# A hybrid encoder layer on eight cores: value projection token-major, ki read once, new order and buffers

## The edit

The stream is now made of slots. A split unit is four slots of 512 columns each, with four hi/lo pairs in flight, and a plain unit is one slot. ki and key 0 come first, a quarter each in turn, in the order of x's chunks; then the values of heads 0 to 3, a row tile of 512 columns at a time between the units of the index queries and the queries; then the halo, the gates and the mixers between keys 1 to 7 and the values of heads 4 to 7. Values are computed token-major: x's tiles are stationary, the 512 columns of four heads move, and the four banks are four blocks of 128 tokens, so no transposition follows. ki's 64 columns are read once and a small matmul folds them onto both halves. The halo units are plain: the own tokens as in other units, and 32 early tokens in four matmuls, each in a quarter of TensorE. x has its own buffers; weights have nine, two more over the key tiles after the last logits, and eight over x, which open one by one during the last values. The banks are given out by a table, and many small steps are placed anew.

```diff
+    def row(kind, n):
+        return [("rows", kind, n, q) for q in range(QUARTERS)]
+
+    slots = [s for pair in zip(row("ki", 0), row("k", 0)) for s in pair]
+    values = [[("vals", g, k // QUARTERS, k % QUARTERS) for k in range(KT)] for g in range(GROUPS_V)]
+    light = steps(("idx", 0), KH) + steps(("q", 0), KH)
+    for heavy, unit in zip(values[0], light):
+        slots += [heavy, unit]
+    light = steps(("halo", 0), KH) + steps(("halo", 1), KH // 2)
+    for name in (("gate", 0), ("pool", 0), ("gate", 1), ("pool", 1), ("gate", 2), ("conv", 0),
+                 ("gate", 3), ("conv", 1), ("gate", 4), ("gate", 5)):
+        light += steps(name, KH if name[0] == "gate" else PW // P // 2)
+    heavy = [s for h in range(1, HEADS) for s in row("k", h)] + values[1]
+    done = 0
+    for n, h in enumerate(heavy):
+        until = -(-(n + 1) * len(light) // len(heavy))
+        slots += light[done:until] + [h]
...
+PARTS = 4
+LEAD = 6
 X_CHUNKS = KT // 4
-LOADS = [("unit", 0), ("x", 0), ("x", 1), ("unit", 1), ("x", 2), ("x", 3)] + [("unit", u) for u in range(2, NU)]
-RAWS, MORE_RAWS = 6, 8
-
-
-def ring():
-
-    free = [(-1.0, b) for b in range(RAWS)] + [(LAST_ROWS + 0.5, b) for b in range(RAWS, RAWS + MORE_RAWS)]
-    held, count, out = {}, {}, []
-    for kind, i in LOADS:
-        free.sort()
-        _, b = free.pop(0)
-        out.append((b, count.get(b, 0), held.get(b)))
-        count[b] = count.get(b, 0) + 1
-        held[b] = (kind, i)
-        free.append((-0.5 + 0.01 * i if kind == "x" else float(i), b))
-    return out
...
-ACC = 3
-PARTS = 3
...
-    at(act, -1, ("own_square", 0), ("all_hi", 0), ("all_square", 0), ("all_hi", 1), ("own_root", 0),
-       ("all_square", 1), ("all_hi", 2), ("all_hi", 3), ("all_square", 2), ("all_square", 3))
-    at(pe, -1, ("own_sum", 0))
-    at(dve, -1, ("own_gain", 0), ("own_sums", 0), ("own_mean", 0), ("all_lo", 0), ("own_factor", 0),
-       ("all_lo", 1), ("all_lo", 2), ("all_lo", 3), ("all_add", 0))
-
-    for piece in range(2 * len(SPLITS)):
-        when = max(SPLITS[piece // 2] - 2, SPLITS[(piece - PARTS) // 2] if piece >= PARTS else -1)
+    at(act, -1, ("split_hi", 0), ("all_hi", 0), ("split_hi", 1), ("split_hi", 2), ("split_hi", 3), ("all_hi", 1))
+    at(dve, -1, ("split_lo", 0), ("all_lo", 0), ("split_lo", 1), ("split_lo", 2), ("split_lo", 3), ("all_lo", 1))
+    for u in range(X_PIECES - PARTS):
+        at(act, u, ("split_hi", PARTS + u))
+        at(dve, u, ("split_lo", PARTS + u))
...
+            at(act, u, ("all_hi", 2 + u // 2))
+            at(dve, u, ("all_lo", 2 + u // 2))
+    at(act, 3, ("own_square", 0))
...
+    for c in range(X_CHUNKS):
+        at(act, 4 + c, ("all_square", c))
+        if c:
+            at(dve, 5 + c, ("all_add", c))
...
+LOADS = [("unit", 0), ("x", 0), ("unit", 1), ("x", 1), ("x", 2), ("x", 3), ("own", 0), ("cst", 0)]
+LOADS += [("unit", u) for u in range(2, NU)]
+RAWS, KEY_RAWS, X_RAWS = 9, 2, KT // 2
+
+
+def ring():
+
+    free = [(-1.0, b, None) for b in range(RAWS)]
+    free += [(LOGITS_AT + 1.0, RAWS + b, ("keys", 0)) for b in range(KEY_RAWS)]
+    free += [(VALUE_AT[1, 2 * i + 1] + 0.0, RAWS + KEY_RAWS + i, ("values", 2 * i + 1)) for i in range(X_RAWS)]
+    count, out = {}, {}
+    for load in LOADS:
+        if load[0] != "unit":
+            continue
+        free.sort(key=lambda f: f[:2])
+        _, b, before = free.pop(0)
+        out[load] = (b, count.get(b, 0), before)
+        count[b] = count.get(b, 0) + 1
+        unit = UNITS[load[1]]
+        if unit[0] == "cols":
+            free.append((float(SLOTS.index(unit)), b, load))
+        else:
+            free.append((HEAVY[LAST_PIECE[unit]] - LEAD + 1.0, b, load))
+    return out
...
+            def ki_fold(_):
+                o = claim(("ki_fold", 0))
+                await_taken(pe, ("ki", 0))
+                pe.matmul(o, fold_both[0:IDX_DIM, :], kiT[0:IDX_DIM, :], start=True, stop=True).then_inc(small_made, 1)
 
...
-            def halo_columns(name, i, s, piece):
-                for tokens, part in ((own_hi, w_hi), (own_hi, w_lo), (own_lo, w_hi)):
-                    for j in range(PIECE // S):
...
+                if name[0] == "halo":
+                    for j in range(4):
+                        k = 2 * i + j // 2 if name[1] == 0 else 4 * i + j
+                        mm = pe.matmul(bank_of(("early", name[1]))[EARLY * j:EARLY * j + EARLY, :], own[:, k, 0:EARLY],
+                                       block_of[:, S * j:S * j + S], start=i == 0, stop=i == units - 1)
+                mm.then_inc(used, 1)
+
...
+                    k, c = 4 * q + j, slice(IDX_DIM * j, IDX_DIM * j + IDX_DIM)
+                    pe.wait_ge(all_lo_done, k + 1)
+                    pe.matmul(o[0:IDX_DIM, :], w_hi[n % PARTS][:, c], all_hi[k][:], start=k == 0, stop=False)
+                    pe.matmul(o[0:IDX_DIM, :], w_hi[n % PARTS][:, c], all_lo[k][:], start=False, stop=False)
+                    mm = pe.matmul(o[0:IDX_DIM, :], w_lo[n % PARTS][:, c], all_hi[k][:], start=False, stop=k == KT - 1)
                 return mm
...
+            def row_quarter(slot):
+                n, (_, kind, h, q) = PIECE_AT[slot], SLOTS[slot]
+                o = claim((kind, h)) if q == 0 else bank_of((kind, h))
+                pe.wait_ge(lo_done, n + 1)
+                if kind == "ki":
+                    mm = ki_quarter(n, o, q)
                     mm.then_inc(used, 1)
-
...
+                for j in range(4):
+                    k = 4 * q + j
+                    wh = w_hi[n % PARTS][:, P * j:P * j + P]
+                    wl = w_lo[n % PARTS][:, P * j:P * j + P]
+                    pe.matmul(o, wh, all_hi[k][:], start=k == 0, stop=False)
+                    pe.matmul(o, wh, all_lo[k][:], start=False, stop=False)
+                    mm = pe.matmul(o, wl, all_hi[k][:], start=False, stop=k == KT - 1)
+                mm.then_inc(used, 1)
+
+            def value_step(slot):
+                n, (_, g, i, q) = PIECE_AT[slot], SLOTS[slot]
+                k = QUARTERS * i + q
+                pe.wait_ge(lo_done, n + 1)
+                wh, wl = w_hi[n % PARTS][:], w_lo[n % PARTS][:]
+                for b in range(KB):
+                    o = claim(("v", g, b)) if k == 0 else bank_of(("v", g, b))
+                    hi, lo = all_hi[k][:, P * b:P * b + P], all_lo[k][:, P * b:P * b + P]
+                    pe.matmul(o, hi, wh, start=k == 0, stop=False)
+                    pe.matmul(o, lo, wh, start=False, stop=False)
+                    mm = pe.matmul(o, hi, wl, start=False, stop=k == KT - 1)
+                mm.then_inc(used, 1)
...
             def split_lo(piece):
-                u, s = SPLITS[piece // 2], piece % 2
+                slot = SLOTS[HEAVY[piece]]
+                unit, q = unit_of(slot), slot[3]
                 dve.wait_ge(hi_done, piece + 1)
-                dve.tensor_tensor(w_lo[piece % PARTS][:], raw_of(("unit", u))[:, s, :],
-                                  w_hi[piece % PARTS][:].bitcast(F32), ALU.subtract).then_inc(lo_done, 1)
+                n = width_of(unit)
+                dve.tensor_tensor(w_lo[piece % PARTS][:, 0:n], raw_of(unit)[:, n * q:n * q + n],
+                                  w_hi[piece % PARTS][:, 0:n].bitcast(F32), ALU.subtract).then_inc(lo_done, 1)
...
             def ki_scale(_):
                 step = ("ki", 0)
...
-                dve.sem_inc(ki_ready, 1)
+                await_slot(dve, ROW_END[step])
+                dve.tensor_tensor(kiT[0:IDX_DIM, :], r_row[0:IDX_DIM, :], bank_of(step)[0:IDX_DIM, :],
+                                  ALU.mult).then_inc(taken(step), 1)
...
-            def v_copy(h):
-                step = ("v_turn", h)
-                await_small(dve, step)
-                if h >= 4:
-                    await_small(dve, ("weigh", h // 2 - 2))
-                dve.tensor_copy(v_n[h % 4][:].rearrange("p b c -> p (b c)"), bank_of(step)).then_inc(taken(step), 1)
+            def v_take(i):
+                g, b = i
+                await_slot(dve, VALUE_END[g])
+                if g == 0:
+                    await_small(dve, ("all_sum", 0))
+                else:
+                    await_small(dve, ("weigh", 1))
+                dve.tensor_copy(v_n[b][:], bank_of(("v", g, b))).then_inc(taken(("v", g, b)), 1)
```

More of the change, by code:

```diff
@@ L45 @@
 NG = FF // GC
+QUARTERS = UNIT // S
+GROUPS_V = AW // S
 C_G1 = 0
-C_ONE = C_G1 + KT
-C_HEAD = C_ONE + P
-C_G2 = C_HEAD
+C_HEAD = C_G1 + KT
+C_ONE = C_HEAD
+C_G2 = C_ONE + P
 C_PS = C_G2 + KT
@@ L68, in steps @@
         return [("cols", name, i, n) for i in range(n)]
[L70 to L75, removed]
@@ L88, in stream @@
     for h in range(2):
-        units += steps(("ff2", h), FF // P // 2)
-    return units
-UNITS = stream()
-NU = len(UNITS)
[L95 to L104, removed]
@@ L129 @@
-RING = {load: place for load, place in zip(LOADS, ring())}
-ACC = 3
-PARTS = 3
[L135 to L149, removed]
+        slots += steps(("ff2", h), FF // P // 2)
```

(253 more changed lines are left out.)

657 lines of the change are left out of this document (286 added, 371 removed).

## The computation

```python
h = _rmsnorm(x, norm1[l])                        # x (1, 512, 2048) float32
proj = jnp.einsum('bsd,de->bse', h, w_in[l])
(u_pool, c_b, c_c, c_x, q, k, v, qi, ki, wi, gate_logits) = jnp.split(proj, pts, axis=-1)
# widths: 512, 512, 512, 512, 1024, 1024, 1024, 512, 64, 8, 6144
a = _multiscale_pool(u_pool, pool_w[l], pool_scale[l])      # trailing windows 2, 4, 8, 16
bconv = _short_conv(c_b, c_c, c_x, conv_w[l])               # c_b * causal_conv3(c_c * c_x)
c = _sparse_attention(q, k, v, qi, ki, wi, topk)            # index scores qi.ki, top 128, softmax
merged = g_0 * (a @ w_pool_out) + g_1 * (bconv @ w_conv_out) + g_2 * (c @ w_attn_out)
x = x + merged @ w_o
f = square(relu(rmsnorm(x, norm2) @ w_ff1))                 # 2048 to 8192
x = x + f @ w_ff2                                           # 8192 to 2048
```

## Where the time went without the edit

| what | value |
|---|---|
| time, median of 3 runs | 913.11 us (911.96 to 937.14) |
| span of the profiled execution, slowest core | 912.1 us (cores 907.2 to 912.1) |
| PE busy | 695.2 us, 76% |
| DVE, ACT, POOL busy | 178.9, 154.3, 12.8 us |
| DMA | 272.59 MB, mean 299 GB/s |
| chain that ended last | DMA 52%, PE 40%, DVE 5%, ACT 3% |
| mean granted TensorE clock | 0.976 to 0.987 of full speed |

### Profiler output for the unedited kernel

One profiled execution on the slowest core, in us unless ns is written; L12 is line 12 of the kernel. 1 busy time (PEld: TensorE's weight loads), 2 busy tenths in 40 slices (PEclk: granted clock), 3 DMA queues, 4 the chain that ended last, 5 costly groups with the idle time before them and its releaser, 6 DMA issues.

```text
span 912.1 us, 7123 instructions; the slowest of 8 cores (907.2 to 912.1 us)
## 1 busy us (share of the span) xinstructions
PE 695.2 (76%) x3056; PEld 318.1 (35%) x3056; DVE 178.9 (20%) x242; ACT 154.3 (17%) x205; POOL 12.8 (1%) x20
## 2 busy tenths in 40 slices
PE   3299888899999999999776666666666666666665
PEld 0166466465656555555221111111111211111111
DVE  2942458753131312231010000000000000000000
ACT  4602544222232323140000000000000000000000
POOL 0000000400000000000000000000000000000000
PEclk9599999999999999999999999999999999999999
DMA  8967546669898899888999999999999999999996
GB/s 274 304 207 235 183 158 231 205 221 300 280 301 297 286 298 300 283 281 272 334 344 346 329 344 345 346 331 340 346 341 330 343 345 346 331 343 347 339 336 235
DMA packets 37902, 272.59 MB, mean 299 GB/s; under 512 B 4208, under 2 KB 4336, under 8 KB 4976
## 3 DMA queue, kind: packets, MB, share of 16 engines
q1 hardware_dynamic: 37872, 272.15, 88.9%
HBM read 271.61 MB, written 0.52 MB: 298 GB/s over the span
## 4 chain that ended last, share of the span: by engine, by line
DMA 52%; PE 40%; DVE 5%; ACT 3%; issue 1%; SPq 0%; ACTq 0%; DVEq 0%
DMA raw<-w 51%; PE banks L687 13%; PE banks L704 7%; PE banks L705 7%; PE banks L706 7%; PE banks L665 2%; DVE w_lo L981 2%; DMA raw<-xT 1%; ACT all_hi L750 1%; DVE work L1053 1%; DVE st L1051 1%; ACT all_sq L755 1%; PE banks L572 1%; DVE all_sq L969 0%; ACT w_hi L764 0%
## 5 line engine op out<-in xcount | busy, mean ns | idle before, releaser
L687 PE MATMUL banks<-raw,f_st 128*64 128x512 f32 x512 | 125.3, 611 | 70.8 <-DMA raw<-w 70.8
L687 PE MATMUL banks<-raw,h2T 128*64 128x512 f32 x512 | 124.0, 604 | 71.7 <-DMA raw<-w 71.7
L704 PE MATMUL banks<-all_hi,w_hi 128*128 128x512 f32 x272 | 109.7, 403 | 21.9 <-DVE w_lo L981 21.9
L687 PE MATMUL banks<-raw,own 128*64 128x512 f32 x512 | 121.0, 612 | 4.0 <-DMA raw<-w 4.0
L705 PE MATMUL banks<-all_lo,w_hi 128*128 128x512 f32 x272 | 107.9, 397 | 0.0
L706 PE MATMUL banks<-all_hi,w_lo 128*128 128x512 f32 x272 | 107.4, 395 | 0.0
L981 DVE TENSOR_TENSOR w_lo<-raw,w_hi 128x1024 fp32r<-128x1024 f32 x58 | 70.6, 1247 | 108.2 <-ACT w_hi L764 107.9
L687 PEld LDWEIGHTS banks<-raw,f_st 128*64 128x64 f32 x512 | 32.8, 137 | 161.8 <-DMA raw<-w 90.9
L687 PEld LDWEIGHTS banks<-raw,h2T 128*64 128x64 f32 x512 | 32.4, 136 | 158.1 <-DMA raw<-w 86.6
L764 ACT ACTIVATE w_hi<-raw 128x1024 fp32r<-128x1024 f32 x58 | 59.4, 1052 | 68.3 <-PE banks L706 40.1
L704 PEld LDWEIGHTS banks<-all_hi,w_hi 128*128 128x128 f32 x272 | 52.0, 191 | 45.1 <-DVE w_lo L981 19.3
(11 more groups left out here) (177 smaller groups left out, 357.7 us busy)
## 6 DMA issues: line engine op xcount, KB each, us to landing
raw<-w SPq DMA_DIRECT2D x253, 1024.0 KB, 32.5
raw<-xT SPq DMA_DIRECT2D x4, 1024.0 KB, 16.6
cst<-cst SPq DMA_DIRECT2D x1, 849.0 KB, 22.9
h_own<-xoT SPq DMA_DIRECT2D x1, 640.0 KB, 6.7
x_res<-xres SPq DMA_DIRECT2D x1, 512.0 KB, 11.7
out<-y SPq DMA_DIRECT2D x2, 256.0 KB, 15.8
cst<-cst SPq DMA_DIRECT2D x1, 72.0 KB, 2.4
```

The costliest lines, as they stand in the source:

```text
L687: mm = pe.matmul(acc_bank(name)[T * half:T * half + T, :], stationary(name, k), raw_of(("unit", u))[:, s, S * half:S * half + S], start=k ...
L704: pe.matmul(o, wh, all_hi[:, k, :], start=first, stop=False)
```

## Expected

The prediction took TensorE to set the pace up to about 439 us and weight loads from there. 913 us less 35 off the TensorE stage and 25 by depth gave near 852 us; it predicted 851 us, 830 to 875.

## Timing with the edit

The edit saved 5.6% of the run time.

| | before | changed |
|---|---|---|
| ratio to the time before, 95% interval | 1 | 0.9438 (0.9420 to 0.9456) |
| median beside the changed kernel | 923.45 us | 861.38 us |
| span of the profiled execution | 912.1 us | 858.6 us |
| PE busy | 695.2 us | 694.9 us |
| DMA | 272.59 MB, mean 299 GB/s | 272.09 MB, mean 317 GB/s |

A forecast was written before the change was run, and what follows sets the result against it.

The forecast's parts named there:

- Loads bound the second half, TensorE the first, and only the first can be won: Whole kernel: TensorE paces to about 439 us, then weight loads at 335 GB/s; the first half loses about 98 us.
- TensorE's work hardly shrinks: Split units stay 189 us and plain ones 130 us, halo units come out equal, some 5 us of value transposes go.
- the value transposes: In TensorE's work on the values: they go, saving some 5 us.
- A halo unit's two parts: Halo units, 2.7 us each before: four plain matmuls (1.8 us) and about 0.9 us for early tokens, so equal.
- 35 us off the TensorE stage, by keys and ki read as x lands, smaller pieces and nine buffers: First stage: about 20 us of work moves into the 20 to 40 us hole, later split waits mostly vanish; 35 us.
- The waits for splits: Later waits of TensorE for splits, some 15 us, mostly vanish with smaller pieces, four in flight.
- The dip of the loads at 100 us: Loads at 100 us, share 0.42: such dips go with nine buffers instead of six that x no longer shares.
- 25 us more by depth, "eight units more in hand": Last values: buffers over x open earlier, loads at full rate perhaps 80 us before stage end; eight units, about 25 us.
- The other side, waits of 1.7 us for each half-sized piece: TensorE stage: some 60 waits for copy and subtraction grow it by 100 us, time near 940 us; slower given 0.03.
- The 0.5 MB of ki: Loads: the 0.5 MB that ki saves is worth 1.5 us.

## Afterwards

### Why the prediction was right, and where it was not

The forecast was 851 us with a range of 830 to 875; the kernel takes 861 us (0.9438 of the time before). The main cause of the gain is TensorE's idle time in the first stage: it fell from 57.8 to 15.5 us of the time up to the first output product, which comes at 425.3 us where it came at 464.4 us. With the ring's depth undone (six ordinary buffers, the extra ones opening after the last value) the kernel still had 35 of its 51 us, and its first output product came 34.3 us before that of the kernel before, in the median of the cores. The other 16 us are the depth: 4.0 MB less had landed by that product, 12 us of loading.

- **Loads bound the second half, TensorE the first, and only the first can be won.** Right. From 460 us on the loads ran at 336 GB/s against 335 before, and what was won is bytes landed by then: 138 MB against 121. The Trainium skill, in "DMA: Bandwidth & Descriptors", section Specifications, gives a core's limit on HBM as about 358 GB/s. The trace agrees: 20 us stretches at a DMA share of 1.00 show up to 345 GB/s in the changed kernel and 347 in its variants.
- **TensorE's work hardly shrinks.** Right: 406.6 us busy up to the first output product before, 409.8 us after, so the 5 us of the value transposes do not show as a fall. The two are not quite the same work, as more of the time before was at the lower granted clock (0.81 from 40 to 60 us and 0.93 from 100 to 140, for 0.91 and 1.00 after). A halo unit's two parts take 1.87 and 1.00 us in the chain of waits, for 2.73 us of three split products.
- **35 us off the TensorE stage, by keys and ki read as x lands, smaller pieces and nine buffers.** Right, and a little low: 39.1 us at the first output product. The first key product starts at 11.2 us and not at 41.5 us. TensorE did 17.7 us more work in the first 40 us, for the 20 forecast. That such a hole counts in full was shown twice. Loading x's last three chunks later made a hole of 10.9 us and cost 12 us. In the kernel before, moving squares and sums behind ki's first split started the keys 6.9 us earlier and brought the end 6.6 us earlier (medians of the cores; 5 us by the ratio). The waits for splits went from 27.8 us to none; 17.6 us of them were the hole at the start, so the later ones were 10.2 us and not 15. A wait of 3.6 us for a copy of the first key remains. Two parts of the 39.1 us are not TensorE's own pace: 8.5 us of the idle time before were waits for loads ahead of the first output product, and some 3 us (8.6 on the slowest core) were lost again when the ring's depth was undone. The dip of the loads at 100 us was to go; it shrank (155 to 195 GB/s, DMA share 0.42 to 0.61).
- **25 us more by depth, "eight units more in hand".** This step failed by size: the forecast was 60 us in all, and this term is the one that fell short. At the first output product the slowest core had 3.9 MB more landed, under four units, worth 12 us (the 0.5 MB of ki makes it 13 us less to load). I had counted buffers that open, and not what could fill them. Most of the lead came from the ordinary buffers: with six of them for nine the kernel took 12 us more (875.3 us), and 3.1 MB less had landed at the first output product, one unit for each buffer left out. With the ten extra buffers opening only after the last value it took 867.4 us, 5 us more by the ratio, with 1.0 MB less landed. While they open, from 340 to 425 us, the loads run at 342 GB/s, for the 300 to 313 GB/s just before; by my estimate from these rates the loads gain only 30 to 40 GB/s on TensorE, 3 MB in 85 us, and part of that fits in nine buffers. So the early reuse of x's space, which was to bring the 25 us, was the smallest part. Fewer buffers also cost TensorE a stall of 3.8 us on the slowest core: a split unit landed late, VectorE stood behind it, and its copy of the values, which frees the bank for the halo's early tokens, came 5.5 us later.
- **The other side, waits of 1.7 us for each half-sized piece.** It did not come: VectorE's split of 512 columns takes 0.67 us and ScalarE's 0.61 us, four pairs are in flight, and PE shows no wait for w_lo.
- **The 0.5 MB of ki.** The bytes fell by it (272.59 to 272.09 MB). That it is worth 1.5 us was only reckoned. Nothing was tried with ki's reading and folding alone, nor with the smaller pieces, token-major values or the plain halo, so how the 35 us divide among them is not shown.

### What to carry to other kernels

Where one engine paces a stage and the loads pace the rest, as here, idle time of that engine at the very start counts in full: a hole of 10.9 us cost 12 us. Give the engine the work that needs the least data, in the order in which that lands, and put squares and sums behind it. Reckon what can fill a buffer before counting buffers: three that were open all along were worth 3.1 MB of lead, ten that opened 85 us before the end of the stage only 1.0 MB. Look also at what stands behind a late load in the fixed order of another engine; here it was the copy that frees a bank. Once the loads run full, cutting the engine's work further gains nothing: of 25.4 us taken from TensorE's stage by a left-out product, 13 us reached the end.

### What was not expected of the hardware

A stall of TensorE can cost more than its length. After 3.8 us without work, in the kernel with six ordinary buffers, the next eight products took 3.18 us where such a group takes 1.94, and the granted clock of that stretch was 0.91 for 1.00, so part of it ran at 1.2 and not at 2.4 GHz. At its first product the engine starts slow too: in the kernel before, the first key products follow each other by 0.43 us and then by 0.23 us, granted clock 0.81 from 40 to 60 us, after 17.6 us of waiting; in the changed kernel the first nine are spaced by 0.43 us, after 11.2 us of waiting, and the next by 0.23. The Trainium skill says in "TensorE: Matmul & The Clock Gate", section What's actually happening, that the throttled state is the default and that activity releases it; the trace agrees. In the changed kernel the granted clock reads 1.00 for that first stretch all the same, so the spacing of the products is the surer sign there.
